# Low parts of the split weights: from GpSimd to VectorE, in a streaming-encoder layer

## The diff under test

VectorE makes the low part of every split slab; GpSimd makes none. Before the work of A step number i (of the 32) VectorE subtracts for all split slabs up to number i + 1, so the low part of a tile stands in VectorE's program at the A step before it. The first is made, as before, inside the norm step.

```diff
-LO_POOL = [n != FIRST_SLAB["S", 0] for n in range(NSLABS)]
-LO_COUNT = [sum(1 for m in SPLIT if m <= n and LO_POOL[m] == LO_POOL[n]) for n in range(NSLABS)]
+LO_COUNT = [sum(1 for m in SPLIT if m <= n) for n in range(NSLABS)]
...
-            for n in range(NSLABS):
-                if LO_POOL[n] and not DIRECT[n]:
-
-                    pool.wait_ge(sem("hi_ready"), ORDER[n] + 1)
-                    g.tensor_tensor(w_lo[SLOT[n]][:], raw[SLOT[n]][:],
-                                    w_hi[ORDER[n] % HI_RING][:].bitcast(F32), ALU.subtract).then_inc(sem("lo_pool"), 1)
...
-                pe.wait_ge(sem("lo_pool" if LO_POOL[n] else "lo_dve"), LO_COUNT[n])
+                pe.wait_ge(sem("lo_ready"), LO_COUNT[n])
...
             def lo_parts(upto):
 
-                while made[0] < min(upto + 1, NSLABS):
-                    n = made[0]
-                    if not (LO_POOL[n] or DIRECT[n]):
-                        dve.wait_ge(sem("hi_ready"), ORDER[n] + 1)
-                        TTO(w_lo[SLOT[n]][:], raw[SLOT[n]][:], w_hi[ORDER[n] % HI_RING][:].bitcast(F32),
-                            ALU.subtract).then_inc(sem("lo_dve"), 1)
-                    made[0] += 1
+                for n in SPLIT[made[0]:upto]:
+                    dve.wait_ge(sem("hi_ready"), ORDER[n] + 1)
+                    TTO(w_lo[SLOT[n]][:], raw[SLOT[n]][:], w_hi[ORDER[n] % HI_RING][:].bitcast(F32),
+                        ALU.subtract).then_inc(sem("lo_ready"), 1)
+                made[0] = max(made[0], upto)
 
             def all_tokens(kind, s):
-                lo_parts(FIRST_SLAB[kind, s] + 1)
+                lo_parts(ORDER[FIRST_SLAB[kind, s]] + 2)
...
-                        lo_parts(FIRST_SLAB["S", 0])
+                        lo_parts(1)
```

## The program it belongs to

```python
h = rmsnorm(x, norm_mix_pre[l])
proj = h @ w_in[l]
(hq, hf, hi, hog, sz, sxbc, sdt, xq, gate_logits) = jnp.split(proj, split_pts, axis=-1)
y_hg = hgrn2_mixer(hq, hf, hi, hog, lb_all[l], hg_norm_w[l]).astype(x.dtype)
y_ssm = mamba2_mixer(sz, sxbc, sdt, conv_w[l], conv_b[l], dt_bias[l], a_log[l],
                     d_skip[l], ssm_norm_w[l]).astype(x.dtype)
...
x = x + rmsnorm(merged @ w_out[l], norm_mix_post[l])
g, u = jnp.split(rmsnorm(x, norm_ffn_pre[l]) @ w_ffn_up[l], 2, axis=-1)
x = x + rmsnorm((jax.nn.silu(g) * u) @ w_ffn_down[l], norm_ffn_post[l])
```

## Baseline

| of the profiled execution | value |
|---|---|
| its time / its span on the slowest core | 515.47 us / 513.6 us |
| TensorE busy | 485.8 us (95%) |
| VectorE busy | 273.9 us (53%) |
| ScalarE busy | 217.2 us (42%) |
| GpSimd busy | 80.2 us (16%) |
| `w_lo` on GpSimd, line 577 | 31 times, 77.2 us, mean 2493 ns |
| TensorE idle before the 88 `act_st` matmuls, ended by the weight DMA | 4.8 us |
| DMA engines, mean busy from 372 us to 500 us | 90% or more in every slice |
| chain that ended last | PE 83%, DMA 7%, DVE 4%, ACT 3% |

### One profiled run, no edit

One profiled execution on the slowest core, in us unless ns is written; L12 is line 12 of the kernel. 1 busy time (PEld: TensorE's weight loads), 2 busy tenths in 40 slices (PEclk: granted clock), 3 DMA queues, 4 the chain that ended last, 5 costly groups with the idle time before them and its releaser, 6 DMA issues.

```text
span 513.6 us, 6883 instructions; the slowest of 8 cores (509.8 to 513.6 us)
## 1 busy us (share of the span) xinstructions
PE 485.8 (95%) x2508; PEld 300.2 (58%) x2508; DVE 273.9 (53%) x497; ACT 217.2 (42%) x371; POOL 80.2 (16%) x53
## 2 busy tenths in 40 slices
PE   4899999999999999999999999999999999999982
PEld 2485556665766586587764665666788853333320
DVE  1756578458864543985448627576551146433212
ACT  3814365225323724763223336774754223422211
POOL 2122112323211130311203212113000000000000
PEclk9999999999999999999999999999999999999996
DMA  8997678877569866345889998999899899999991
GB/s 211 340 338 242 205 220 248 250 215 210 173 198 259 242 196 197 105 150 146 249 241 281 334 298 243 280 344 341 263 307 339 273 259 310 331 343 304 336 328 34
DMA packets 39730, 130.78 MB, mean 255 GB/s; under 512 B 4305, under 2 KB 8657, under 8 KB 39442
## 3 DMA queue, kind: packets, MB, share of 16 engines
q1 hardware_dynamic: 35008, 125.36, 78.6%
q10 hardware_dynamic: 4690, 4.99, 3.6%
HBM read 130.07 MB, written 0.26 MB: 254 GB/s over the span
## 4 chain that ended last, share of the span: by engine, by line
PE 83%; DMA 7%; DVE 4%; ACT 3%; issue 1%; SPq 1%; DVEq 0%; ACTq 0%
PE bank L609 33%; PE bank L694 32%; DMA raw<-in_stream 4%; PE bank L622 4%; DMA h_tok<-in_x 3%; PE bank L702 2%; PE bank L807 2%; PE bank L828 2%; PE bank L862 1%; PE bank L845 1%; PE bank L818 1%; PE bank L821 1%; PE bank L830 1%; PE bank L768 1%; DVE cv L1290 1%
## 5 line engine op out<-in xcount | busy, mean ns | idle before, releaser
L577 POOL TENSOR_TENSOR w_lo<-raw,w_hi 128x1024 fp32r<-128x1024 f32 x31 | 77.2, 2493 | 271.7 <-ACT w_hi L903 271.7
L609 PE MATMUL bank<-h_hi,w_hi 128*128 128x512 f32 (+1 forms) x264 | 105.2, 399 | 1.4 <-issue 1.4
L609 PE MATMUL bank<-h_hi,w_lo 128*128 128x512 f32 (+1 forms) x264 | 101.4, 384 | 0.0
L609 PE MATMUL bank<-h_lo,w_hi 128*128 128x512 f32 (+1 forms) x264 | 101.4, 384 | 0.0
L971 ACT ACTIVATE btmp<-bank 64x512 f32<-64x512 f32 x51 | 29.8, 592 | 120.3 <-PE bank L694 119.7
L694 PE MATMUL bank<-raw,own_st 128*64 128x512 f32 (+1 forms) x288 | 73.8, 601 | 0.0
L1290 DVE SCALAR_TENSOR_TENSOR cv<-xpad,cols,cv 128x512 f32<-128x512 f32 x72 | 68.1, 945 | 2.5
L609 PEld LDWEIGHTS bank<-h_hi,w_hi 128*128 128x128 f32 x264 | 49.6, 188 | 27.9 <-issue 17.9
L609 PEld LDWEIGHTS bank<-h_hi,w_lo 128*128 128x128 f32 x264 | 49.6, 188 | 10.2
L609 PEld LDWEIGHTS bank<-h_lo,w_hi 128*128 128x128 f32 x264 | 49.7, 188 | 9.4 <-issue 0.5
L1288 DVE TENSOR_SCALAR cv<-xpad,cols 128x512 f32<-128x512 f32 x24 | 15.3, 639 | 69.0 <-ACT xpad L935 63.7
(11 more groups left out here) (266 smaller groups left out, 559.6 us busy)
## 6 DMA issues: line engine op xcount, KB each, us to landing
raw<-in_stream SPq DMA_DIRECT2D x234, 512.0 KB, 10.1
h_tok<-in_x SPq DMA_DIRECT2D x4, 512.0 KB, 9.9
xt<-in_x ACTq DMA_DIRECT2D x4, 512.0 KB, 8.6
memT<-in_memT ACTq DMA_DIRECT2D x1, 1024.0 KB, 10.6
mem<-in_mem ACTq DMA_DIRECT2D x1, 1024.0 KB, 9.5
q_tok<-in_x_own ACTq DMA_DIRECT2D x1, 256.0 KB, 10.4
zg<-in_post ACTq DMA_DIRECT2D x1, 256.0 KB, 11.8
zg<-in_fpost ACTq DMA_DIRECT2D x1, 256.0 KB, 9.5
```

Source lines behind the costliest of these rows:

```text
L577: g.tensor_tensor(w_lo[SLOT[n]][:], raw[SLOT[n]][:], w_hi[ORDER[n] % HI_RING][:].bitcast(F32), ALU.subtract).then_inc(sem("lo_pool"), 1)
L609: last = mm(bank[use % 2][:, c], l[:, w], rr[:, k, c], start=k == 0 and j == 0, stop=k == KT - 1 and j == 2)
```

## Forecast, written ahead of the run

TensorE was taken to bound the kernel in the A tiles; waits of about 1.3 us (f 3), 2.1 us (f 7) and 0.2 us (second S tile), about 3.5 us, less half a microsecond, gave 518.6 us, range 515.6 to 521.5.

## Timing with the edit

New time over old: 1.0183, so slower.

The kernel after takes 525.42 us (median of 4, 524.82 to 526.38) where the kernel before took 515.82 us in the same comparison: a ratio of 1.0183, 95% interval 1.0164 to 1.0202. It is 1.8% slower, about 9.6 us.

The account below looks back on a forecast made before the run.

Parts of the forecast that it names:

- the forecast's 3.0 us: A tiles: new TensorE waits before f 3, f 7 and the second S tile, about 3.5 us, less half a microsecond absorbed.
- TensorE bounds the stage: A tiles: TensorE is busy without a gap where the change acts, so it bounds the kernel there.
- never waited for a low part made by GpSimd: A tiles: TensorE never waited for GpSimd's low parts, so the 77 us taken from GpSimd lie on no path.
- 38 us more work fit into VectorE's idle time: S tiles: 31 subtractions of 1.22 us fit where VectorE waits about 3 us for ScalarE's copy of the bank.
- the low part of f 7 comes 2.1 us late: f 7: merge of brssm 2 ends near 361.7, low part near 362.9, wanted at 360.8; wait about 2.1 us.
- With 2.1 us of stretching gone the chain ends near 320.4 to 321: f 3: behind the shortened chain hgC 0 the low part comes near 321.9; TensorE waits about 1.3 us.
- At nearly every S tile it arrives early: S tiles: VectorE arrives early and waits about 3 us for ScalarE's bank copy, so the subtraction fits into idle time.
- The second S tile: Second S tile: TensorE may wait 0.2 us there.
- I take off half a microsecond: Weight stream behind f 7: it partly waits for f 7's end, so little is absorbed; half a microsecond off the sum.
- The way to the other side: f stage: prefetch hides the two waits, vanished stretching pulls in the own-token chains at its end; 514.5 us.

Follow-up runs that it names:

- f 3 alone repaired: Against the kernel after, only the low part of f 3 stands earlier, before hgC 0; 521.5 us, 1.0134 of before.

## Looking back

### Why the prediction was wrong

The main cause: VectorE follows its program order, and at three of the 32 A tiles, S 5, f 3 and f 7, the low part stood behind a chain of VectorE operations that ended after TensorE was ready. TensorE waited 2.45 us before S 5, 3.20 us before f 3 and 2.15 us before f 7, and its clock fell after these waits. With only these three low parts moved a few operations forward, and all 32 still on VectorE, the kernel took 512.5 us (0.9965 of before); with only these three moved from GpSimd to the late places, it took 524.3 us (1.0215), more than the change's own 1.0183. 518.6 us was forecast, slower was right, and 525.4 us came. Three terms hold most of what the forecast's 3.0 us lacked: the wait before S 5 was left out (2.45 us), that before f 3 was taken 1.9 us too short, and the clock was left out (2.8 us for a mean core).

- That TensorE bounds the stage: right. That it "never waited for a low part made by GpSimd", so that GpSimd's 77 us lie on no path: wrong by a small term. In the kernel before TensorE waited 0.88 us before S 23 and 0.56 us before f 5, on every core, and started each tile 0.10 us after GpSimd's subtraction for it had ended. The profile puts both waits down to "issue". The change took them away, 1.4 us that the forecast's sum does not name.
- That 38 us more work fit into VectorE's idle time: right as a whole. Its busy time went from 273.9 to 278.3 us only, as the stretching under GpSimd's subtractions went away (convolution operation 945 to 752 ns). The Trainium skill ("SBUF — State Buffer", section on the two separate sides) tells of a port pair that VectorE and GpSimd hold one at a time, for a whole instruction. The trace of before agrees: an operation that takes 0.55 us alone took 2.62 us from 350.58 us on, where a GpSimd subtraction ran from 350.56 to 352.91.
- That the low part of f 7 comes 2.1 us late behind the merge of brssm 2: right, 2.15 us on the profiled core, and 2.15 us again when only the low parts of S 5, f 3 and f 7 were moved from GpSimd to VectorE. Here the 2 us taken off the chain were won: the merge ended 2.8 us after TensorE was ready for f 7 before (363.66 against 360.81), and 0.8 us after the change (371.24 against 370.44).
- "With 2.1 us of stretching gone the chain ends near 320.4 to 321", so f 3 waits 1.3 us: wrong, it waited 3.20 us. The scans did get 2.1 us shorter (4.47 to 2.34 us for two, the rows below from before, core 4, and from after, core 1), but the last operation of the chain waits for ScalarE, and its idle time grew from 1.14 to 3.26 us instead.

```profile
314.35 4.47 DVE L1511 TENSOR_TENSOR_SCAN G<-G,seg 128x512 f32<-128x512 f32 x2
```

```profile
318.48 2.34 DVE L1502 TENSOR_TENSOR_SCAN G<-G,seg 128x512 f32<-128x512 f32 x2
```

  ScalarE's timeline in the kernel after (core 1) shows what it was doing:

```profile
321.13 1.28 ACT L903 ACT_TABLE_LOAD   x1 [1.62 <-PE bank L695]
322.43 0.60 ACT L912 ACTIVATE qf<-bank 128x512 f32<-128x512 f32 x1
323.04 1.28 ACT L903 ACT_TABLE_LOAD   x1
324.34 1.06 ACT L1067 ACTIVATE G<-G 128x1024 f32<-128x1024 f32 x1
```

  It waits for the transposes of q, loads a table, makes qf, loads a table again and only then makes the exponentials that hgC 0 wants. VectorE's scans had ended at 320.82. The bracket of the row of this operation in the kernel before already named ScalarE as what ended its wait; a shorter VectorE chain could only lengthen that wait. Against TensorE the operation didn't move at all: it began 0.75 us after TensorE was ready for f 3 before (321.31 against 320.56) and 0.74 us after (325.43 against 324.69). With nothing taken off, the trace of before gives 322.54 + 1.22 - 320.56 = 3.20 us, the wait that was measured. The Trainium skill ("ScalarE: Activation LUTs", What ACT_TABLE_LOAD costs) gives about 1.28 us for the load and another 1.38 us for a drain. The loads here show 1.28 us, and the next operation starts 0.02 us after them, so of the drain nothing is seen at this place, and the measurement decides.
- "At nearly every S tile it arrives early": the word "nearly" hid S 5, a wait of 2.45 us that the sum left out. VectorE's timeline of the kernel before (core 4):

```profile
73.12 5.04 DVE L1619 SCALAR_TENSOR_TENSOR cf<-c_raw,cols,cf 128x64 f32<-128x64 f32 x24
78.32 0.55 DVE L1288 TENSOR_SCALAR cv<-xpad,cols 128x512 f32<-128x512 f32 x1 [0.15 <-DVE cf L1619]
```

  and the chain that ended last, of the same core:

```profile
76.97 5.68 PE bank L609 x24
```

  TensorE started S 5 at 76.97 us, while VectorE was at the convolution of C until 78.16. A subtraction behind it could not end before 79.4: 2.4 us late, to be read from the trace before. 2.45 us was measured, and with only the low part of S 5 moved ahead of this chain the wait was gone.
- The clock was no term of the sum. In the kernel before no stretch at these tiles is below full clock. After the waits 14 of 24 were (three tiles on eight cores), at 1.6 us each, 2.8 us for a mean core. The Trainium skill ("TensorE: Matmul & The Clock Gate", What's actually happening) says that a hardware block sets the clock by how busy TensorE has been recently; the rows agree with it as far as the clock, between 24 us and 500 us, fell only behind the new waits.
- The second S tile: 0.2 us forecast. In the kernel after it waited 0.67 us on the slowest core, 0.34 us on one other and not at all on six, 0.1 us for a mean core. A small term, of about the right size.
- "I take off half a microsecond" for what is absorbed: 1.5 us came back, and not in the weight stream but in the small gaps of the A stages. The two waits for GpSimd (0.88 and 0.56 us) and two for VectorE (0.19 and 1.07 us) went away, and two of 0.60 us for VectorE came.
- The way to the other side, prefetch hiding the waits and the vanished stretching paying out, at 514.5 us: nothing hid the waits. That something is gained is real, but could be seen only with the waits gone: with the three low parts moved forward the kernel was 0.35% faster than before. Most of the gain, 1.5 of 1.9 us of mean span, lies in the A stages, in the gaps just named, not in the own-token chains at the end of the f stage.

### What to carry to other kernels

When work moves to an engine that has idle time, its share of busy time says little: for every piece, compare when the operation ahead of it in that engine's program ends with when the consumer wants the result. Go through all pieces, also the ones behind one-off work such as a short chain in the middle of a regular stage, and put each piece in front of an operation that waits for another engine. Take a saving off a chain only up to its next wait on another engine. Look at what ran until just before a wait that the profile puts down to "issue": five such waits here, two before and three after the change, ended 0.10 us behind a low part. And count a gap of TensorE with what its clock may lose behind it.

### What the runs showed of the hardware

Waits of 2.15 to 3.20 us on a TensorE that had been busy almost without a gap were followed by a lower clock, but not always. Over the profiled executions of the five kernels that had such waits, counted tile by tile and core by core, the clock fell behind 60 of 96 of them. At the same three tiles it fell in none of 72 cases where the wait was absent: 24 in the kernel before, 24 with all three low parts earlier, and 8 at the tile repaired in each of the other three. The length of the wait doesn't order it: 22 of 32 at the tile that waited 2.15 us, 18 of 32 at 2.45 us, 20 of 32 at 3.20 us; at 2.15 us the clock fell on 3 of 8 cores in the kernel after and on all 8 with f 3 alone repaired. A fall mostly cost one tile of 24 matmuls 7.1 to 7.4 us in place of 5.7; three tiles, all of f 3, took 8.4 to 8.6 us. What decides whether it falls was not tried.

VectorE operations stretched by about 2 us beside a GpSimd subtraction of 2.4 us, and without GpSimd the convolution's 72 operations all ran in 750 to 755 ns, where before some took up to 2779 ns; a subtraction of 128x1024 takes 1.22 us on VectorE and 2.4 us on GpSimd.
